# Latent attention: another order of work, mixes in pairs, a ring of eight probability chunks

## Chip, cores and metric

The kernel runs on one core of one Trainium2 chip. The metric is the device time in microseconds, as the median of several runs. Times inside the kernel come from one profiled execution.

## The reference

The reference is a two-layer backbone: layer 0 mixes tokens by windowed attention, layer 1 by multi-head latent attention, and each is followed by a mixture of experts. The change lies in the attention of layer 1 alone:

```
q = (rms_norm(c_q, q_norm) @ w_uq).reshape(B, n, 16, 64 + 32)     # rotary on the last 32
kv = (rms_norm(c_kv, kv_norm) @ w_ukv).reshape(B, n, 16, 64 + 64)
k_all = concat([k, kc]); v_all = concat([v, vc])                  # 1024 + 256 = 1280 keys
s = einsum('bqhd,bkhd->bhqk', q, k_all).astype(float32) * scale
p = softmax(s, axis=-1)
o = einsum('bhqk,bkhd->bqhd', p, v_all)
```

There are 16 heads, 1024 queries and 1280 keys.

## The kernel before

`stage_latent_attention` (L1034) gets the normalised latents (`cqT`, `ckvT`) and works through 16 steps. A step is one pair of heads and one half of the queries (512 of them); even and odd steps share a pair, so an odd step also prepares the keys of the next pair. The 1280 keys are ten chunks of 128. For each chunk c and head j of the pair there is a position i = 2c + j, so a step has 20 positions (`POS`).

At each position TensorE computes the scores of 128 keys by 512 queries as three products with split operands (`chunk`, L1222 to L1224, into `ps_b[j]`), and ScalarE takes the exponential into a slot of the ring `probs` (`exps`, L1320). `mix` (L1231) multiplies the probabilities of one chunk by the values, for both heads, into `ps_o`. VectorE sums the probabilities of head 0 (`add`, L1387 and L1390), GpSimd those of head 1 (L1139 and L1142). When a step has ended, `denominators` (L1239) turns the sums into column sums, and VectorE's `finish` takes their reciprocal (L1396) and multiplies the outputs by it (L1401).

Between these positions the next step s+1 is prepared:

- `project_q` (L1184): queries of the next step, four halves behind positions 1 to 4. VectorE rotates them in `turn` (L1353 to L1355), ScalarE copies and rounds them (L1301, L1308), VectorE computes the rest of the split (`rest_q`, L1361; `rest_k`, L1367 for keys in odd steps).
- `unit` (L1200): eight times a block of 128 queries against all 1280 keys, into the tile `ps_a`, of which VectorE takes the maximum (`maximum`, L1373). A unit waits for the maximum of the unit before, as both use the same PSUM tile; the first waits until both query projections have been read by `turn` and `copy_q`.
- `rows` (L1209): transposes four maxima columns into one row for each head; `row` (L1379, on VectorE) negates it and puts it into the queries as an extra row, so that `chunk` subtracts it. The chunk at position 0 or 1 of the next step waits for it.
- `project_k` (L1171): after even steps.

Nothing is reordered at run time: each engine runs the order written in its block, and the tables `UNIT_AT`, `ROWS_AT`, `MIX_AT`, `TAIL_AT` and `DENOM_AT` say behind which position TensorE does what. At one position the order is: chunk, tail mix of the step before, denominators of the step before, half a query projection, unit, mix, rows. The positions of the exponentials, copies and rounding on ScalarE and the order of the calls on VectorE (last loop of its block) are written out as well. `exps` waits until the chunk that last held its slot of the ring has been mixed and added.

Of the kernel before, what the change touches and what calls it, by code (L numbers as in the profile page):

```python
# [1033 lines left out]
def stage_latent_attention(nc, io, dr, const, cqT, ckvT, kT):  # L1034

    STEPS, CH, RING, POS = 16, NT_ALL, 6, 2 * NT_ALL
    PAIRS = B_HEADS // 2
    KQ, KV = B_QR // P, B_KVR // P  # L1040
    UN, ADDS = 8, CH - 1
    UNIT_AT = {6: (0, 0), 8: (0, 1), 9: (0, 2), 11: (0, 3), 13: (1, 0), 14: (1, 1), 16: (1, 2), 18: (1, 3)}
    ROWS_AT = {13: 0, 19: 1}
    MIX_AT = {6: 0, **{2 * c + 5: c for c in range(1, 8)}}
    TAIL_AT = {0: 8, 1: 9}
    DENOM_AT = 3

    with Stage(nc, "mla") as st:
        wq, wk = st.sb("wq", [P, KQ, 2, P]), st.sb("wk", [P, KV, 2, B_NOPE])
# [30 lines left out]
        with nc.Block() as block:  # L1080
# [71 lines left out]
            def _(pe):  # L1152
# [98 lines left out]
                for s in range(STEPS):  # L1251
                    nxt = s + 1 < STEPS
                    for i in range(POS):
                        chunk(s, i // 2, i % 2)
                        if s and i in TAIL_AT:
                            mix(s - 1, TAIL_AT[i])
                        if s and i == DENOM_AT:
                            denominators(s - 1)
                        if nxt and 1 <= i <= 4:
                            project_q(s + 1, (i - 1) // 2, (i - 1) % 2)  # L1260
                        if nxt and i in UNIT_AT:
                            unit(s + 1, *UNIT_AT[i])
                        if i in MIX_AT:
                            mix(s, MIX_AT[i])
                        if nxt and i in ROWS_AT:
                            rows(s + 1, ROWS_AT[i])
                    if s % 2 == 0 and s // 2 + 1 < PAIRS:
                        project_k(s // 2 + 1)
# [4 lines left out]
            @block.scalar  # L1273
            def _(act):
                for n in range(2):
                    for t in range(NT_ALL):
                        u = n * NT_ALL + t
                        act.wait_ge(v_full, u + 1)
                        nc.scalar.activation(v_all[:, t, n * HV:(n + 1) * HV, :], a_bank(u % 3).rearrange("p (h e) -> p h e", e=B_V),
                                             ACT.Copy).then_inc(v_read, 1)  # L1280

                def copy_k(p, n):
                    at, size = N_CUTS[n]
                    act.wait_ge(k_full, 3 * p + n + 1)
                    if p:
                        act.wait_ge(k_split, 2 * p)
                    for j in range(2):
                        nc.scalar.activation(kT[j][0:B_NOPE, at:at + size], a_bank(n)[j * B_NOPE:(j + 1) * B_NOPE, 0:size],
                                             ACT.Copy).then_inc(k_copied, 1)

                def round_k(p, j):
                    act.wait_ge(k_copied, 6 * p + 5 + j)
                    if p >= 2:
                        act.wait_ge(key_scored, 2 * POS * (p - 1))
                    nc.scalar.activation(k_hi[p % 2][j][0:B_QD, :], kT[j][0:B_QD, :], ACT.Copy).then_inc(k_rounded, 1)

                def copy_q(s, j):
                    act.wait_ge(q_full, 2 * s + j + 1)
                    if s:
                        act.wait_ge(q_split, 2 * s + j - 1)  # L1300
                    nc.scalar.activation(q_raw[j][0:B_NOPE, :], a_bank(j)[0:B_NOPE, :], ACT.Copy).then_inc(q_copied, 1)  # L1301

                def round_q(s, j):
                    act.wait_ge(q_copied, 2 * s + j + 1)
                    act.wait_ge(q_turning, 3 * (2 * s + j + 1))
                    if s >= 2:
                        act.wait_ge(key_scored, POS * (s - 1))
                    nc.scalar.activation(q_hi[s % 2][j][0:B_QD, :], q_raw[j][0:B_QD, :], ACT.Copy).then_inc(q_rounded, 1)  # L1308

                def exps(s, c, j):  # L1310
                    n = CH * s + c
                    act.wait_ge(key_scored, exp_at(s, c, j))
                    if n >= RING and j == 0:
                        act.wait_ge(mixed, n - RING + 1)
                        act.wait_ge(first_added, added_at(*divmod(n - RING, CH)))
                    if n >= RING and j == 1:
                        act.wait_ge(second_added, added_at(*divmod(n - RING, CH)))
                    if n < 4 and j == 0:
                        act.wait_ge(v_full, 2 * NT_ALL)
                    nc.scalar.activation(probs[:, n % RING, j, :], ps_b[j][:, :], ACT.Exp, scale=B_SCALE).then_inc(exp_done, 1)  # L1320

                for n in range(3):
                    copy_k(0, n)
                for j in range(2):
                    round_k(0, j)
                for j in range(2):
                    copy_q(0, j)
                for j in range(2):
                    round_q(0, j)
                for s in range(STEPS):  # L1330
                    nxt = s + 1 < STEPS
                    keys = s % 2 == 1 and nxt
                    for i in range(POS):
                        if keys and i < 3:
                            copy_k((s + 1) // 2, i)
                        exps(s, i // 2, i % 2)
                        if nxt and i in (2, 4):
                            copy_q(s + 1, i // 2 - 1)
                        if nxt and i in (4, 6):
                            round_q(s + 1, i // 2 - 2)  # L1340
                        if keys and i in (3, 5):
                            round_k((s + 1) // 2, i // 2 - 1)

            @block.vector
            def _(dve):
# [17 lines left out]
                def rest_k(p, j):  # L1363
                    dve.wait_ge(k_rounded, 2 * p + j + 1)
                    if p >= 2:
                        dve.wait_ge(key_scored, 2 * POS * (p - 1))
                    nc.vector.tensor_tensor(k_lo[p % 2][j][0:B_QD, :], kT[j][0:B_QD, :], k_hi[p % 2][j][0:B_QD, :], ALU.subtract).then_inc(k_split, 1)  # L1367
# [4 lines left out]
                        dve.wait_ge(row_full, 2 * s + j - 1)  # L1372
                    nc.vector.tensor_reduce(top[:, 4 * j + u:4 * j + u + 1], ps_a[:, 0:TALL], AX, ALU.max).then_inc(max_ready, 1)  # L1373

                def row(s, j):
                    dve.wait_ge(row_full, 2 * s + j + 1)
                    if s >= 2:
                        dve.wait_ge(key_scored, POS * (s - 1))
                    nc.vector.tensor_scalar(q_hi[s % 2][j][B_QD:B_QD + 1, :], ps_m[0:1, :], -1.0, None, ALU.mult).then_inc(row_ready, 1)  # L1379

                def add(s, c):
                    here, sum_at = (CH * s + c) % RING, acc[s % 2][0]
                    dve.wait_ge(exp_done, exp_at(s, c, 0))
# [25 lines left out]
                for j in range(2):  # L1409
                    for u in range(4):  # L1410
                        maximum(0, j, u)
                    row(0, j)
                for s in range(STEPS):
                    z, nxt = s + 1, s + 1 < STEPS
                    keys = s % 2 == 1 and nxt
                    if s:
                        add(s - 1, 9)
                    if nxt:
                        turn(z, 0)
                    add(s, 1)  # L1420
                    if s:
                        finish(s - 1)
                    if nxt:
                        turn(z, 1)
                    add(s, 2)
                    if nxt:
                        rest_q(z, 0)
                        maximum(z, 0, 0)
                        rest_q(z, 1)
                    add(s, 3)  # L1430
                    if keys:
                        rest_k(z // 2, 0)
                    if nxt:
                        maximum(z, 0, 1)
                    add(s, 4)
                    if keys:
                        rest_k(z // 2, 1)
                    if nxt:
                        maximum(z, 0, 2)
                        maximum(z, 0, 3)  # L1440
                    add(s, 5)
                    if nxt:
                        maximum(z, 1, 0)
                        row(z, 0)
                    add(s, 6)
                    if nxt:
                        maximum(z, 1, 1)
                        maximum(z, 1, 2)
                    add(s, 7)
                    if nxt:  # L1450
                        maximum(z, 1, 3)
                        row(z, 1)
                    add(s, 8)
                add(STEPS - 1, 9)
                finish(STEPS - 1)


# [890 lines left out]
```

## Time and profile before

| | |
|---|---|
| median of 3 runs | 4174.45 us (4169.91 to 4187.52) |
| profiled execution | 4168.1 us, span 4166.2 us |
| mean granted TensorE clock | 0.896 |
| stage of latent attention in the span | 2303 to 3073 us: 770 us, 18% |
| busy in that stretch | TensorE 700.84, VectorE 506.06, ScalarE 259.17, GpSimd 188.63 us |
| granted TensorE clock in that stretch | 0.93 |

The stage's 16 steps are much alike, so one even step and the last one are read in detail. A timeline row gives the start, the length and, in brackets, for how long the engine was idle before and what released it. Matmuls overlap, so what one costs is the distance from its start to the start of the next, not its length.

### The profile page before, as it was taken

Reading aid. Unit: us, or ns where it says so; the run is one execution under the profiler, and the core shown is the slowest. Engines: PE = TensorE matmul, PEld = TensorE weight load, DVE = VectorE, ACT = ScalarE, POOL = GpSimd, SP = SyncE. Lnnn points to the kernel's source line nnn. Section 1 sums busy time; section 2 is a strip of 40 time slices with the busy share of each in tenths; the row PEclk is TensorE's granted clock in tenths of the full one; section 3 lists DMA queues with packets and bytes.
Section 4 is the critical chain, followed back from the end, with each engine's and each line's share of the span. In section 5 each row is a group of like instructions: output and inputs, shape, how many; then the busy total and the mean of one; then the engine's idle time right before and its main releaser. Section 6 shows DMA issues by size and latency. Waiting matters only on the chain. (4 is left out here: it accounts for less than half of the span.)

```text
span 4166.2 us, 41786 instructions
## 1 busy us (share of the span) xinstructions
PE 3273.1 (79%) x13654; PEld 2134.9 (51%) x13654; DVE 2278.1 (55%) x2162; ACT 1526.0 (37%) x1526; POOL 819.3 (20%) x515
## 2 busy tenths in 40 slices
PE   4599799978549999995087899989979189999980
PEld 0256566644337777774053444444434177777760
DVE  0211344423437777774722666666633377777766
ACT  0100222211136666663222333333311166666652
POOL 0010000002122222220400222222222222222214
PEclk7699899989779999998598899999989599999995
DMA  9611232252169999995510000000032199999965
GB/s 385 234 57 47 65 105 89 90 185 101 42 230 355 359 360 360 361 357 212 204 53 17 8 11 11 12 16 11 6 113 106 73 346 357 361 363 359 360 261 181
DMA packets 154899, 751.87 MB, mean 180 GB/s; under 512 B 37680, under 2 KB 64368, under 8 KB 121168
## 3 DMA queue, kind: packets, MB, share of 16 engines
q1 hardware_dynamic: 127568, 651.50, 41.9%
q0 software_dynamic: 16688, 56.23, 3.7%
q10 hardware_dynamic: 10528, 42.67, 2.5%
q8 instruction: 64, 1.05, 0.1%
q14 instruction: 51, 0.42, 0.0%
HBM read 640.34 MB, written 115.25 MB: 181 GB/s over the span
## 5 line engine op out<-in xcount | busy, mean ns | idle before, releaser
L2092 DVE TENSOR_TENSOR moe_wd_lo<-moe_wd,moe_wd_hi 128x4096 fp32r<-128x4096 f32 x71 | 314.2, 4426 | 301.9 <-ACT moe_wd_hi L2024 301.9
L2024 ACT ACTIVATE moe_wd_hi<-moe_wd 128x4096 fp32r<-128x4096 f32 x71 | 257.5, 3627 | 342.7 <-DVE moe_y L2110 338.9
L1320 ACT ACTIVATE mla_probs<-mla_ps_b 128x512 f32<-128x512 f32 x320 | 189.8, 596 | 455.0 <-PE mla_ps_b L1224 449.6
L2092 DVE TENSOR_TENSOR moe_wg_lo<-moe_wg,moe_wg_hi 128x4096 fp32r<-128x4096 f32 x71 | 313.7, 4418 | 27.6 <-ACT moe_wg_hi L2024 27.5
L1949 PE MATMUL moe_ps_y<-moe_wd_hi,moe_aT_hi 128*128 128x512 f32 x568 | 233.3, 411 | 120.2 <-DVE moe_aT_lo L2092 120.2
L2092 DVE TENSOR_TENSOR moe_wu_lo<-moe_wu,moe_wu_hi 128x4096 fp32r<-128x4096 f32 x71 | 313.5, 4416 | 2.3 <-ACT moe_wu_hi L2024 2.3
L1937 POOL DMA_INDIRECT moe_rows<-scratch_h,moe_index x71 | 295.0, 4154 | 57.6 <-POOL moe_index L1934 57.6
L2024 ACT ACTIVATE moe_wu_hi<-moe_wu 128x4096 fp32r<-128x4096 f32 x71 | 258.1, 3636 | 74.6 <-DMA moe_wu<-in_moe_w_up 74.6
L1949 PE MATMUL moe_ps_g<-moe_wg_hi,moe_xT_hi 128*128 128x512 f32 x568 | 235.2, 414 | 42.5 <-DVE moe_xT_lo L2092 24.2
L2024 ACT ACTIVATE moe_wg_hi<-moe_wg 128x4096 fp32r<-128x4096 f32 x71 | 257.5, 3627 | 8.2 <-DMA moe_wg<-in_moe_w_gate 7.9
L1373 DVE TENSOR_REDUCE mla_top<-mla_ps_a 128x1 f32<-128x1280 f32 x128 | 190.6, 1489 | 115.6 <-PE mla_ps_a L1200 115.6
L1934 POOL COPY moe_index<-ff_tokens 128x1 int32 (+1 forms) x71 | 51.6, 727 | 974.9 <-PE moe_ps_x L1959 964.3
L1142 POOL TENSOR_TENSOR mla_acc<-mla_acc,mla_probs 128x512 f32<-128x512 f32 x128 | 163.4, 1276 | 406.1 <-ACT mla_probs L1320 406.1
L1949 PE MATMUL moe_ps_u<-moe_wu_hi,moe_xT_hi 128*128 128x512 f32 x568 | 230.5, 406 | 0.0
L1951 PE MATMUL moe_ps_g<-moe_wg_hi,moe_xT_lo 128*128 128x512 f32 x568 | 227.4, 400 | 0.0
L1950 PE MATMUL moe_ps_g<-moe_wg_lo,moe_xT_hi 128*128 128x512 f32 x568 | 227.4, 400 | 0.0
L1950 PE MATMUL moe_ps_y<-moe_wd_lo,moe_aT_hi 128*128 128x512 f32 x568 | 225.5, 397 | 0.0
L1951 PE MATMUL moe_ps_y<-moe_wd_hi,moe_aT_lo 128*128 128x512 f32 x568 | 225.4, 397 | 0.0
L1950 PE MATMUL moe_ps_u<-moe_wu_lo,moe_xT_hi 128*128 128x512 f32 x568 | 224.6, 395 | 0.0
L1951 PE MATMUL moe_ps_u<-moe_wu_hi,moe_xT_lo 128*128 128x512 f32 x568 | 224.5, 395 | 0.0
L742 ACT ACTIVATE wat_probs<-wat_ps_b 128x512 f32<-128x512 f32 x168 | 100.4, 598 | 280.6 <-PE wat_ps_b L669 167.9
L1231 PE MATMUL mla_ps_o<-mla_probs,mla_v_all 128*64 128x512 f32 x640 | 195.6, 694 | 1.7 <-DVE mla_outs L1401 1.7
(257 smaller groups left out, 6466.5 us busy)
## 6 DMA issues: line engine op xcount, KB each, us to landing
moe_wg<-in_moe_w_gate SPq DMA_DIRECT2D x71, 2048.0 KB, 11.3
moe_wu<-in_moe_w_up SPq DMA_DIRECT2D x71, 2048.0 KB, 11.5
moe_wd<-in_moe_w_down SPq DMA_DIRECT2D x71, 2048.0 KB, 8.9
mods_w<-in_ada_w SPq DMA_DIRECT2D x24, 2048.0 KB, 27.7
scratch_y<-moe_y ACTq DMA_DIRECT2D x71, 512.0 KB, 10.4
scratch_y<-wat_zeros SPq DMA_DIRECT2D x14, 1024.0 KB, 4.3
scratch_y<-wat_zeros SPq DMA_DIRECT2D x26, 512.0 KB, 2.7
out_x<-scratch_x SPq DMA_DIRECT2D x18, 512.0 KB, 4.7
```

The lines of the kernel that those rows point to most:

```text
L742: nc.scalar.activation(probs[s % 2][:, c, :], ps_b[n % 2][:, :], ACT.Exp, scale=A_SCALE).then_inc(exp_done, 1)
L1142: nc.gpsimd.tensor_tensor(sum_at[:, :], sum_at[:, :], probs[:, here, 1, :], ALU.add).then_inc(second_added, 1)
L1231: last = nc.tensor.matmul(ps_o[j * B_V:(j + 1) * B_V, :], v_all[:, c, 2 * (s // 2) + j, :], probs[:, (CH * s + c) % RING, j, :], start=(c ...
L1320: nc.scalar.activation(probs[:, n % RING, j, :], ps_b[j][:, :], ACT.Exp, scale=B_SCALE).then_inc(exp_done, 1)
L1373: nc.vector.tensor_reduce(top[:, 4 * j + u:4 * j + u + 1], ps_a[:, 0:TALL], AX, ALU.max).then_inc(max_ready, 1)
L1934: nc.gpsimd.tensor_copy(index[b][:, :], tokens[:, bass.ds(n, 1)]).then_inc(index_ready, 1)
L1937: pool.indirect_dma_start(rows[b][:, :], None, dr["h"], bass.IndirectOffsetOnAxis(index[b][:, :], 0)).then_inc(gathered[b], 16)
L1949: nc.tensor.matmul(out, hi[:, k, :], w_hi[:, k, at], start=(k == 0), stop=False)
L1950: nc.tensor.matmul(out, hi[:, k, :], w_lo[:, k, at], start=False, stop=False)
L1951: last = nc.tensor.matmul(out, lo[:, k, :], w_hi[:, k, at], start=False, stop=(k == chunks - 1))
L2024: nc.scalar.activation(flat(hi), flat(tile), ACT.Copy).then_inc(ready, 1)
L2092: nc.vector.tensor_tensor(flat(lo), whole, flat(hi), ALU.subtract).then_inc(split, 1)
```

## The change

- Mixes come in pairs behind positions 7, 11, 15 and 19 (before: one each behind 6, 7, 9, 11, 13, 15, 17, 19), and the two left over together behind position 1 of the next step (before: one behind 0, one behind 1).
- The ring of probability chunks has eight slots (before: six).
- The denominators of the step before come behind position 2 (before: 3).
- The units of the next step come behind positions 6, 8, 9, 11, 12, 14, 15, 17 (before: 6, 8, 9, 11, 13, 14, 16, 18).
- `row`, the negated copy of the maxima, is done by ScalarE, behind positions 14 and 19, and no longer by VectorE.
- On VectorE the finish of the step before comes ahead of the sum of chunk 1, and maxima and key splits stand in another order among the sums.

```diff
-    STEPS, CH, RING, POS = 16, NT_ALL, 6, 2 * NT_ALL
+    STEPS, CH, RING, POS = 16, NT_ALL, 8, 2 * NT_ALL
...
-    UNIT_AT = {6: (0, 0), 8: (0, 1), 9: (0, 2), 11: (0, 3), 13: (1, 0), 14: (1, 1), 16: (1, 2), 18: (1, 3)}
+    UNIT_AT = {6: (0, 0), 8: (0, 1), 9: (0, 2), 11: (0, 3), 12: (1, 0), 14: (1, 1), 15: (1, 2), 17: (1, 3)}
     ROWS_AT = {13: 0, 19: 1}
-    MIX_AT = {6: 0, **{2 * c + 5: c for c in range(1, 8)}}
-    TAIL_AT = {0: 8, 1: 9}
-    DENOM_AT = 3
+    MIX_AT = {7: (0, 1), 11: (2, 3), 15: (4, 5), 19: (6, 7)}
+    TAIL_AT = {1: (8, 9)}
+    DENOM_AT = 2
...
                         if s and i in TAIL_AT:
-                            mix(s - 1, TAIL_AT[i])
+                            for c in TAIL_AT[i]:
+                                mix(s - 1, c)
...
                         if i in MIX_AT:
-                            mix(s, MIX_AT[i])
+                            for c in MIX_AT[i]:
+                                mix(s, c)
...
+                def row(s, j):
+                    act.wait_ge(row_full, 2 * s + j + 1)
+                    if s >= 2:
+                        act.wait_ge(key_scored, POS * (s - 1))
+                    nc.scalar.activation(q_hi[s % 2][j][B_QD:B_QD + 1, :], ps_m[0:1, :], ACT.Copy, scale=-1.0).then_inc(row_ready, 1)
...
+                        if nxt and i in (14, 19):
+                            row(s + 1, i // 19)
...
-                def row(s, j):
-                    dve.wait_ge(row_full, 2 * s + j + 1)
-                    if s >= 2:
-                        dve.wait_ge(key_scored, POS * (s - 1))
-                    nc.vector.tensor_scalar(q_hi[s % 2][j][B_QD:B_QD + 1, :], ps_m[0:1, :], -1.0, None, ALU.mult).then_inc(row_ready, 1)
-
...
-                    add(s, 1)
                     if s:
                         finish(s - 1)
+                    add(s, 1)
                     if nxt:
                         turn(z, 1)
...
                     add(s, 3)
-                    if keys:
-                        rest_k(z // 2, 0)
                     if nxt:
                         maximum(z, 0, 1)
                     add(s, 4)
-                    if keys:
-                        rest_k(z // 2, 1)
                     if nxt:
                         maximum(z, 0, 2)
-                        maximum(z, 0, 3)
+                    if keys:
+                        rest_k(z // 2, 0)
                     add(s, 5)
                     if nxt:
+                        maximum(z, 0, 3)
                         maximum(z, 1, 0)
-                        row(z, 0)
                     add(s, 6)
                     if nxt:
                         maximum(z, 1, 1)
-                        maximum(z, 1, 2)
+                    if keys:
+                        rest_k(z // 2, 1)
                     add(s, 7)
                     if nxt:
+                        maximum(z, 1, 2)
+                    add(s, 8)
+                    if nxt:
                         maximum(z, 1, 3)
-                        row(z, 1)
-                    add(s, 8)
```

## Rows read from the trace of the kernel before

**Rows 1.** Waits of PE, 2303 to 3073 us: total us, times, longest.
```profile
PE mla_ps_a L1200 <- DVE mla_q_raw L1355: 41.9, 15, 2.9
PE mla_ps_a L1200 <- DVE mla_top L1373: 21.2, 22, 1.4
PE mla_ps_o L1231 <- DVE mla_outs L1401: 1.7, 1, 1.7
```

**Rows 2.** Timeline of PE, first half of an even step: start, us, instruction.
```profile
2598.99 1.88 PE L1184 MATMUL mla_ps_a<-layer_cqT,mla_wq 128*128 128x512 f32 x4
...
2601.50 1.08 PE L1239 MATMUL mla_ps_d<-mla_acc,all_ones 128*64 128x512 f32 x4
2602.51 1.98 PE L1184 MATMUL mla_ps_a<-layer_cqT,mla_wq 128*128 128x512 f32 x4
...
2611.24 1.41 PE L1200 MATMUL mla_ps_a<-mla_k_hi,mla_q_hi 96*128 96x512 f32 x3 [2.93 <-DVE mla_q_raw L1355]
```

**Rows 3.** Timeline of DVE, the same half step.
```profile
2600.91 0.69 DVE L1353 TENSOR_TENSOR mla_q_cos<-mla_ps_a,layer_rope_b 32x512 f32<-32x512 f32 x1 [5.76 <-PE mla_ps_a L1184]
...
2602.36 1.73 DVE L1355 TENSOR_TENSOR mla_q_raw<-mla_q_cos,mla_q_sin 32x512 f32<-32x512 f32 x1
...
2604.84 3.36 DVE L1396 RECIPROCAL mla_inv<-mla_ps_d 128x512 f32<-128x512 f32 x1
...
2608.96 0.69 DVE L1353 TENSOR_TENSOR mla_q_cos<-mla_ps_a,layer_rope_b 32x512 f32<-32x512 f32 x1
```

**Rows 4.** Stretches: width, PE busy (instructions), granted clock, DMA share, GB/s.
```profile
2317.67:2325.67 8.00, 6.58 (x26) 1.00 0.10 26
...
2610.80:2617.40 6.60, 6.16 (x14) 0.50 0.00 1
...
3047.50:3050.90 3.40, 3.40 (x8) 0.51 0.00 0
```

**Rows 5.** Timeline of all engines in the last step: mixes alone and in a row.
```profile
3060.83 0.50 PE L1222 MATMUL mla_ps_b<-mla_q_hi,mla_k_hi 97*128 97x512 f32 x1
...
3061.17 0.40 PE L1223 MATMUL mla_ps_b<-mla_q_lo,mla_k_hi 96*128 96x512 f32 x1
...
3061.64 0.40 PE L1222 MATMUL mla_ps_b<-mla_q_hi,mla_k_hi 97*128 97x512 f32 x1
...
3062.43 1.08 PE L1231 MATMUL mla_ps_o<-mla_probs,mla_v_all 128*64 128x512 f32 x4
...
3063.44 0.50 PE L1222 MATMUL mla_ps_b<-mla_q_hi,mla_k_hi 97*128 97x512 f32 x1
...
3066.38 0.14 PEld L1231 LDWEIGHTS mla_ps_o<-mla_probs,mla_v_all 128*64 128x64 f32 x2 [0.28 <-issue]
3066.81 0.14 PEld L1231 LDWEIGHTS mla_ps_o<-mla_probs,mla_v_all 128*64 128x64 f32 x2 [0.28 <-issue]
```

**Rows 6.** Timeline of DVE: a moved row, an add and a reduction behind it.
```profile
2592.95 0.68 DVE L1379 TENSOR_SCALAR mla_q_hi<-mla_ps_m 1x512 fp32r<-1x512 f32 x1 [0.73 <-PE mla_ps_m L1209]
...
2620.76 1.78 DVE L1390 TENSOR_TENSOR mla_acc<-mla_acc,mla_probs 128x512 f32<-128x512 f32 x1
2622.47 1.48 DVE L1373 TENSOR_REDUCE mla_top<-mla_ps_a 128x1 f32<-128x1280 f32 x1
```

**Rows 7.** Timeline of POOL (GpSimd) in the same step: adds of chunks 1, 2, 4.
```profile
2602.28 1.27 POOL L1139 TENSOR_TENSOR mla_acc<-mla_probs 128x512 f32<-128x512 f32 x1 [8.92 <-ACT mla_probs L1320]
2608.62 1.26 POOL L1142 TENSOR_TENSOR mla_acc<-mla_acc,mla_probs 128x512 f32<-128x512 f32 x1 [5.08 <-ACT mla_probs L1320]
...
2620.72 1.28 POOL L1142 TENSOR_TENSOR mla_acc<-mla_acc,mla_probs 128x512 f32<-128x512 f32 x1 [2.61 <-ACT mla_probs L1320]
```

**Rows 8.** Timeline of PE: units in an odd (2577) and an even step.
```profile
2577.50 0.85 PE L1200 MATMUL mla_ps_a<-mla_k_hi,mla_q_hi 96*128 96x512 f32 x3 [1.06 <-DVE mla_top L1373]
...
2618.58 0.74 PE L1200 MATMUL mla_ps_a<-mla_k_hi,mla_q_hi 96*128 96x512 f32 x3
...
2620.90 0.84 PE L1200 MATMUL mla_ps_a<-mla_k_hi,mla_q_hi 96*128 96x512 f32 x3 [0.90 <-DVE mla_top L1373]
```

More of the change, by code:

```diff
@@ L1329, in _ @@
                     round_q(0, j)
+                for j in range(2):
+                    row(0, j)
                 for s in range(STEPS):
@@ L1411, in _ @@
                         maximum(0, j, u)
-                    row(0, j)
                 for s in range(STEPS):
@@ L1447, in _ @@
                         maximum(z, 1, 1)
-                        maximum(z, 1, 2)
+                    if keys:
+                        rest_k(z // 2, 1)
                     add(s, 7)
                     if nxt:
+                        maximum(z, 1, 2)
+                    add(s, 8)
+                    if nxt:
                         maximum(z, 1, 3)
-                        row(z, 1)
-                    add(s, 8)
-                add(STEPS - 1, 9)
+                add(STEPS - 1, CH - 1)
                 finish(STEPS - 1)
```

## Prediction

> **What bounds the kernel now.** Only the stage of latent attention is touched, 2303 to 3073 us of the span, so everything is read there. I took the waits of TensorE first [rows 1]: in 770 us it sits idle for another engine 65 us in all, and three lines hold it: 15 waits for the rotated queries (41.9 us), 22 for a reduction (21.2 us), one for the outputs (1.7 us). TensorE executes in program order, so the stage is its work laid end to end plus these waits plus what a lowered clock costs. The timeline of one even step (s = 6, from about 2592 us) then shows that every step has two halves. The first runs from the first key chunk to unit(s+1, 0, 0), where TensorE waits 2.93 us for VectorE [rows 2]. In this half VectorE's chain is what ends last: from the start of the first turn at 2600.91 to the unit at 2611.24 are 10.33 us in which VectorE never rests [rows 2, 3]. The second half runs from that unit to the end of the step. There TensorE's own work ends last, but for places where a unit follows the one before too soon: each unit writes the same PSUM tile and must wait for the reduction of the one before.
>
> **The clock.** After the 2.93 us of idleness TensorE works at half clock: 0.50 granted from 2610.80 to 2617.40 us, which is the lower level, 1.2 GHz [rows 4]. Waits of up to 1.4 us in step 0 left it at 1.00, 2.4 GHz; after the 1.7 us wait for the outputs in the last step there is a stretch of 3.4 us at about 0.51 [rows 1, 4]. Half clock for 6.2 us of work costs some 3.1 us a step now.
>
> **Part 1: two mixes in a row.** A mix alone is read in the last step, where nothing else lies between [rows 5]. From a mix (3062.43) to the next chunk (3063.44) are 1.01 us. When mixes follow each other, weight loads come 0.43 us apart, two groups for a mix, so an added mix costs 0.86: 0.15 less. A chunk pass takes 0.235 us (0.47 for the two from 3061.17 to 3061.64), but 0.34 behind a mix (3060.83 to 3061.17), and the chunk ahead of a mix takes 0.79 where three passes make 0.70: 0.10 and 0.09 more. So a pair saves 0.15 + 0.10 + 0.09 = 0.34 us: one pair (the tail) in the first half, four in the second, 1.4 us.
>
> **Part 2: the first half.** The denominators move from behind chunk position 3 to behind position 2, ahead of the last half of the first query projection. The first turn waits for that projection, so they now stand before it: 1.01 us (2601.50 to 2602.51), 0.09 for the chunk that runs ahead of them, 0.10 because a projection behind them is 1.98 long and not 1.88 [rows 2]; less 0.34 for the tail pair: +0.86. The ring of eight delays no exponential (position c now needs the mix of c - 8, done some positions earlier).
>
> The negated row of maxima moves from VectorE to ScalarE. On VectorE it took 0.68 us and began 0.73 after its engine was free [rows 6]. In a step after an odd one, the second chunk needs that row; it had a mix between itself and the first chunk that covered the row, and the tail pair now stands behind it instead. Its cost lies between 0 and 0.7; I take 0.17 us, as the first chunk still covers most. After even steps the key projection hides it.
>
> VectorE's chain itself: turn, add, finish, turn becomes turn, finish, add, turn, the same instructions. The finish lasts from 2604.84 to 2608.96, 4.12 us [rows 3]. Before, the add stood ahead of it and met nothing. Now it begins 4.12 us later, when GpSimd's add of chunk 2 runs: that add begins at 2608.62 now [rows 7], and comes 1.1 us earlier against the turn because the denominators no longer lie before its chunk. So GpSimd covers 6.5 to 7.8 us after the first turn's start, and VectorE's add would begin at 7.3. Where these two meet, VectorE ends 0.54 after GpSimd: it took 1.78 instead of 0.69 at 2620.76, with GpSimd at 2620.72 [rows 6, 7]. That gives +0.28. The unit starts 0.86 + 0.28 = 1.13 us later after an even step and 1.30 later after an odd one, mean 1.2. TensorE has 1.1 us of work less between the projection and the unit, so its idle time grows from 2.93 to about 4.4 us. 14 steps: +17 us (step 0 has no tail, no denominators and no finish).
>
> The Trainium skill (SBUF — State Buffer, Who interferes with whom) says that a VectorE instruction with two SBUF inputs contends with a GpSimd instruction that reads SBUF, and that whichever starts first keeps the port for its whole length. The 1.78 us above agrees with it; by this rule an add that begins first loses nothing, which is rival C below.
>
> **Part 3: the second half.** Units stood behind positions 6, 8, 9, 11, 13, 14, 16, 18 and stand behind 6, 8, 9, 11, 12, 14, 15, 17; mixes no longer lie between most of them. Two units are at least 2.32 us apart (2618.58 to 2620.90: unit, reduction of 1.48, handover) [rows 6, 8]. By position, in an even step, with a chunk at 0.70, a unit at 0.57, a pair at 1.87:
> - 8 to 9 is as before, a wait of 0.9 to 1.0.
> - 9 to 11: the reduction of the unit behind 9 waits for VectorE's add of chunk 4, which meets GpSimd's (the 1.78 above), and ends 5.34 us after the unit behind 8 began (2622.47 + 1.48 - 2618.58) [rows 6, 8]. A mix lay in between and nothing was lost. Now two chunks follow alone: TensorE is there at 4.41 and may go at about 5.40. New wait: 1.0.
> - 11 to 12: the pair stands between, so nothing in even steps. In odd ones VectorE has a subtraction of the key split (1.5 us) ahead of this reduction, and it too meets GpSimd: a wait of 1.1, which replaces the one of 1.06 that odd steps have now for the other subtraction [rows 8].
> - 14 to 15: only a chunk between. The bare period gives 2.32 less 1.27 = 1.05; VectorE's add of chunk 6 begins within 0.1 us of GpSimd's and pushes it to 1.6. New wait: 1.6 (1.05 to 1.7).
> - 15 to 17: the pair covers it.
> So +2.6 of waits and some +0.3 where an instruction starts anew after one (0.84 for a unit's first passes instead of 0.74 [rows 8]), less 1.4 for four pairs: +1.6 us (0.4 to 2.0). 15 steps: +24 us.
>
> **Part 4: the rest.** In the last step the 1.7 us wait for the outputs mostly goes, because the denominators come a chunk earlier and the first pair later, and with it its low clock (1.6 us); pairs give 1.4 more: -4.5 (-2 to -6). The low clock of the other steps I leave as it is: a longer idle may hold more of the low stretch (down to -0.7 a step) or the fall may come later (up to +0.5). The moved row frees VectorE of 1.4 us a step, where it is not late. Outside the stage nothing changes.
>
> Sum: 17 + 24 - 4.5 = +36.5 us on the profiled execution's 4168.1, 4204.6. The median of the three runs, 4174.45, is 6.3 above it, so I predict 4211 us.
>
> **Rivals.**
> A. As summed: 4211, its own range 4198 to 4222. Chance 0.47.
> B. The new waits lower the clock too. The wait of 1.6 us at position 15 lies between 1.4, which did not, and 1.7, which did. Priced by the last step, 1.6 us in each of 15 steps: +24, 4235. Against it: no wait for a reduction has done so yet. Chance 0.15.
> C, not slower. The near ties fall the other way. Several of VectorE's operations begin within 0.1 us of GpSimd's: its third one of the first turn at 2602.36 against 2602.28, 1.73 us long where the second turn's takes 0.69 [rows 3, 7], and the adds of chunks 2 and 6. It decides where VectorE begins first by any margin: if GpSimd comes second in each, the first half loses 1.05 + 0.28 and the second some 0.7: 14 x 1.33 + 15 x 0.7 = 29 us back, +7, 4181, no difference to be measured. Against it: both sides of each tie hang on the same projection or chunk, which keeps their distance. Chance 0.20.
> D. C, and more of the low stretch falls into the idle time, 0.7 us x 14 = 10: 4171; half of this chance stands for more than that, down to 4150, as where several of the new waits fall short together. Chance 0.18.
> That the pairs don't save 0.34 us each, because something holds the second mix, I count inside A: each waits for an exponential four positions back.
>
> **From cases to numbers.** About 0.5%, 21 us, is what a measurement of this kernel can tell from no change. Slower: most of A and all of B, 0.60. Within: C, half of D, A's lower edge, 0.31. Faster: the other half of D, 0.09. The range takes from the priced case of D to just above B: 4170 to 4238.
>
> **What would show it.** Right: TensorE's waits for the rotated queries near 4.4 us each (sum about 62 us); waits for the reductions about 50 to 60 us in all, near 45 of them instead of 22, the longest 1.6; a pair followed by a chunk after 1.87 us; every step some 2.8 us longer than before; VectorE's add of chunk 1 longer than 0.9. Wrong: the waits for queries stay at 3 us, or the units behind 11 and 15 go without waiting. B shows as a second stretch at 0.50 in a step. What would break the sum most is another order of arrival at VectorE than I laid out, since four of its terms rest on it.

## The result and the profile after

| | before | after |
|---|---|---|
| median | 4174.45 us | 4222.59 us (4219.02 to 4227.44, 3 runs) |
| profiled execution | 4168.1 us | 4219.02 us |
| span | 4166.2 us | 4217.2 us |
| latent attention in the span | 770 us | 818 us |

The changed kernel takes 1.0107 times as long, with a 95% interval of 1.0076 to 1.0138. The stage alone is 48 us longer, so all but about 3 us of the difference lie there.

In the rows PE stands for TensorE, DVE for VectorE, ACT for ScalarE and POOL for GpSimd. TensorE's waits in the stage, which answer to [rows 1] (total, times, longest):

```profile
PE mla_ps_a L1200 <- DVE mla_q_raw L1367: 62.9, 15, 4.4
PE mla_ps_a L1200 <- DVE mla_top L1385: 56.8, 52, 1.6
```

Waits for the rotated queries grew from 41.9 to 62.9 us, those for reductions from 21.2 to 56.8, and the one for the outputs is gone. That is 55 us more of idleness, against some 27 us that the pairs were to save.

The same even step as before (s = 6), timeline of PE; the start of one row to the start of the next is what an instruction costs:

```profile
2612.93 0.60 PE L1209 MATMUL mla_ps_m<-all_ident,mla_top 128*1 128x128 f32 x4
2613.28 0.48 PE L1222 MATMUL mla_ps_b<-mla_q_hi,mla_k_hi 97*128 97x512 f32 x1
...
2614.39 0.47 PE L1222 MATMUL mla_ps_b<-mla_q_hi,mla_k_hi 97*128 97x512 f32 x1 [0.17 <-issue]
...
2619.76 1.08 PE L1239 MATMUL mla_ps_d<-mla_acc,all_ones 128*64 128x512 f32 x4
2620.76 1.98 PE L1184 MATMUL mla_ps_a<-layer_cqT,mla_wq 128*128 128x512 f32 x4
...
2633.42 0.92 PE L1200 MATMUL mla_ps_a<-mla_k_hi,mla_q_hi 96*128 96x512 f32 x3 [4.43 <-DVE mla_q_raw L1367]
...
2639.12 0.74 PE L1200 MATMUL mla_ps_a<-mla_k_hi,mla_q_hi 96*128 96x512 f32 x3
...
2641.45 0.85 PE L1200 MATMUL mla_ps_a<-mla_k_hi,mla_q_hi 96*128 96x512 f32 x3 [0.89 <-DVE mla_top L1385]
...
2644.56 0.86 PE L1200 MATMUL mla_ps_a<-mla_k_hi,mla_q_hi 96*128 96x512 f32 x3 [0.88 <-DVE mla_top L1385]
2645.35 1.94 PE L1231 MATMUL mla_ps_o<-mla_probs,mla_v_all 128*64 128x512 f32 x8
2647.22 0.50 PE L1222 MATMUL mla_ps_b<-mla_q_hi,mla_k_hi 97*128 97x512 f32 x1
...
2653.46 0.84 PE L1200 MATMUL mla_ps_a<-mla_k_hi,mla_q_hi 96*128 96x512 f32 x3 [1.58 <-DVE mla_top L1385]
2654.23 3.50 PE L1231 MATMUL mla_ps_o<-mla_probs,mla_v_all 128*64 128x512 f32 x8
2657.66 0.59 PE L1222 MATMUL mla_ps_b<-mla_q_hi,mla_k_hi 97*128 97x512 f32 x1
...
2663.20 0.60 PE L1209 MATMUL mla_ps_m<-all_ident,mla_top 128*1 128x128 f32 x4
```

The pair at 2645.35 costs 1.87 us to the next chunk. The pair at 2654.23, behind the longest wait, costs 3.43. The reason is the granted clock (width, PE busy, clock, DMA share, GB/s):

```profile
2654.60:2657.60 3.00, 3.00 (x8) 0.50 0.00 0
```

VectorE in the same step, which answers to [rows 3] and [rows 6]:

```profile
2622.79 0.69 DVE L1365 TENSOR_TENSOR mla_q_cos<-mla_ps_a,layer_rope_b 32x512 f32<-32x512 f32 x1 [10.94 <-PE mla_ps_a L1184]
...
2624.24 1.74 DVE L1367 TENSOR_TENSOR mla_q_raw<-mla_q_cos,mla_q_sin 32x512 f32<-32x512 f32 x1
2626.00 3.36 DVE L1402 RECIPROCAL mla_inv<-mla_ps_d 128x512 f32<-128x512 f32 x1
...
2630.00 1.10 DVE L1393 TENSOR_TENSOR mla_acc<-mla_probs 128x512 f32<-128x512 f32 x1
2631.14 0.69 DVE L1365 TENSOR_TENSOR mla_q_cos<-mla_ps_a,layer_rope_b 32x512 f32<-32x512 f32 x1
```

And GpSimd, which answers to [rows 7]:

```profile
2624.16 1.26 POOL L1139 TENSOR_TENSOR mla_acc<-mla_probs 128x512 f32<-128x512 f32 x1 [11.06 <-ACT mla_probs L1328]
2629.30 1.26 POOL L1142 TENSOR_TENSOR mla_acc<-mla_acc,mla_probs 128x512 f32<-128x512 f32 x1 [3.87 <-ACT mla_probs L1328]
```

And ScalarE, which now negates the second row of maxima; the chunk at 2614.39 comes right behind it:

```profile
2613.56 0.58 ACT L1316 ACTIVATE mla_q_hi<-mla_ps_m 1x512 fp32r<-1x512 f32 x1 [1.80 <-PE mla_ps_m L1209]
```

From the last row of maxima of one step (L1209) to the first unit, and from there to the last row of the next step, each step splits into its two halves. With the starts read in this way for all steps:

| | before | after | difference, all steps |
|---|---|---|---|
| first half after an odd step | 18.92 us | 20.50 us | |
| first half after an even step (with the key projection) | 23.22 us | 24.40 us | +19 us (14 steps) |
| second half, step 0 | 25.3 us | 28.1 us | |
| second half, other even steps | 27.4 to 27.7 us | 29.8 to 30.7 us | |
| second half, odd steps | 28.6 to 29.2 us | 29.8 to 31.6 us | +33 us (15 steps) |
| last step, from its row to the end | 38.0 us | 34.5 us | -3.5 us |

These sum to +48.5 us, the stage's growth. Only the second half varies from step to step, and it does so with how often and where the clock falls.

### The profile page after: what moved, and what is told of

Same layout as the page of the kernel before. It is cut to its first block and busy times, and to the rows that moved or that the text cites. A ratio compares the mean times of both kernels' runs of the same rounds, so it can differ in the third digit from the quotient of the medians.

```text
span 4217.2 us, 41782 instructions
## 1 busy us (share of the span) xinstructions
PE 3269.9 (78%) x13654; PEld 2149.4 (51%) x13654; DVE 2291.9 (54%) x2130; ACT 1544.5 (37%) x1558; POOL 824.6 (20%) x515
## 5 line engine op out<-in xcount | busy, mean ns | idle before, releaser
L1200 PE MATMUL mla_ps_a<-mla_k_hi,mla_q_hi 96*128 96x512 f32 (+1 forms) x384 | 115.5, 413 | 134.7 <-DVE mla_top L1385 69.5
```

Source lines behind the costliest of these rows:

```text
L1200: last = nc.tensor.matmul(ps_a[:, at:at + size], q_hi[s % 2][j][0:B_QD, u * P:(u + 1) * P], k_hi[p % 2][j][0:B_QD, at:at + size], start=Tr ...
```

## The experiments

All times stand beside the kernel before, run on the same chip in the same job; the expectations were written before each run. The changed kernel itself ran only in the first job. The kernel before varied between the jobs (4169 to 4176 us), so a difference against the changed kernel is good to some 5 us.

### The denominators' place

```diff
-    DENOM_AT = 2
+    DENOM_AT = 3
```

> The changed kernel with one part undone: the denominators stand behind position 3 again. My theory: the first half of a step is set by VectorE's chain, which starts when the first query projection ends; 1.0 us of denominators now stand ahead of that projection, so the chain starts 1.1 to 1.2 us earlier again, VectorE's add of chunk 1 begins ahead of GpSimd's and takes 0.69 instead of 1.10, and TensorE's wait for the rotated queries falls from 4.43 to about 3.0 us. 14 steps at -1.4 are -20; more of the low clock falls on work again (+10 at most). So 4203 to 4213 beside 4222.6 for the changed kernel. Rival: the loss of the first half comes from VectorE's new order (finish ahead of the add) and not from the denominators' place: then 4222 and no shorter first half.

Measured: 4184.15 us, ratio 1.0025 (1.0014 to 1.0036). TensorE's waits:

```profile
PE mla_ps_a L1200 <- DVE mla_top L1385: 60.0, 54, 1.6
PE mla_ps_a L1200 <- DVE mla_q_raw L1367: 40.2, 15, 2.8
```

The first half is 1.63 us shorter (18.86 and 22.77 us), 0.2 more than I expected, and VectorE's add of chunk 1 takes 0.68 us. But the whole gain is 38 us where 10 to 20 were expected. The rest is clock, and I had its sign wrong: I expected more low clock on work. TensorE's work at the lower level fell from 103 to 59 us in the stage (added up from the granted clock), worth about 22 us. Units of an even and of an odd step (0.50 is 1.2 GHz, 1.00 is 2.4 GHz):

```profile
2526.10:2532.10 6.00, 6.00 (x14) 0.50 0.00 0
2578.50:2584.50 6.00, 5.46 (x23) 1.00 0.01 3
```

Both units come after the same 2.8 us of idleness; behind the first the clock is low, behind the second it isn't, and so in each later pair of steps. So an idle time of this size may or may not lower the clock. The same holds for the wait of 1.58 us behind 15. It stands in all 15 steps here as in the changed kernel, where a short stretch of low clock follows it in 12 of them; here one follows in only two. In a later step:

```profile
2646.51 0.86 PE L1200 MATMUL mla_ps_a<-mla_k_hi,mla_q_hi 96*128 96x512 f32 x3 [1.58 <-DVE mla_top L1385]
```

```profile
2644.00:2652.00 8.00, 6.42 (x29) 1.00 0.00 0
```

Undoing the denominators' move alone gives back most of what the change loses, and more than half of that through the clock.

### VectorE's order around the finish

```diff
+                    add(s, 1)
                     if s:
                         finish(s - 1)
-                    add(s, 1)
```

> The changed kernel with VectorE's add of chunk 1 ahead of the finish again, nothing else. My theory: the add then meets nothing and takes 0.69 instead of 1.10, so TensorE's wait for the rotated queries falls from 4.43 to about 4.1 us: 4 to 6 us in all, 4216 to 4220. Rival: the order on VectorE is what the first half lost: the wait falls to about 3 us and the kernel to 4200 or below.

Measured: 4220.24 us, ratio 1.012 (1.010 to 1.014), which can't be told from the changed kernel's. The wait shows it, with 58.8 us in all instead of 62.9:

```profile
PE mla_ps_a L1200 <- DVE mla_q_raw L1367: 58.8, 15, 4.1
```

The add takes 0.69 us again and every first half is 0.3 us shorter. The order by itself is worth this much and no more.

### The units' places

```diff
-    UNIT_AT = {..., 14: (1, 1), 15: (1, 2), 17: (1, 3)}
+    UNIT_AT = {..., 14: (1, 1), 16: (1, 2), 18: (1, 3)}
```

> The changed kernel with the last two units behind positions 16 and 18, as before, instead of 15 and 17. My theory: the wait of 1.58 us for a reduction, two positions after the unit behind 14, goes, and one of 0.4 to 0.9 comes behind 18 in its place, as two chunks stand between: -1.0 x 15 = -15 us. With the long wait gone, TensorE's second low-clock stretch (3.4 us, in most steps) goes too, another 1.7 us where it was: -15 to -20. Sum 4185 to 4195 beside 4222.6. Rival: the short stretches of low clock come from something else, such as the two waits of 0.88 us near the step's middle: then they stay, and the kernel gets to 4208 only.

Measured: 4196.65 us, ratio 1.0049 (1.0032 to 1.0065), 26 us below the changed kernel.

```profile
PE mla_ps_a L1200 <- DVE mla_q_raw L1367: 62.9, 15, 4.4
PE mla_ps_a L1200 <- DVE mla_top L1385: 39.0, 52, 1.0
```

The 1.58 us wait became one of 0.17 to 0.64 behind 18. With it the second stretch of low clock left all steps; those behind the 4.43 us wait stayed. So the second stretch needed that wait, and the two of 0.88 us, which are still there, don't bring it; that the wait alone isn't enough, denom3 showed. The time lies 1.65 us above the range. This gain and the 38 us of denom3 make more than the 48 us that the change loses, so the two can't be added.

### The ring

```diff
-    STEPS, CH, RING, POS = 16, NT_ALL, 8, 2 * NT_ALL
+    STEPS, CH, RING, POS = 16, NT_ALL, 6, 2 * NT_ALL
```

> The changed kernel with the ring of six slots instead of eight. My theory: the ring changes nothing, since with pairs behind 7, 11, 15, 19 and 1 each exponential that writes a slot comes at least two positions after the mix of the slot's last chunk even with six: 4222.6 within 0.2%. Rival: six slots hold the exponentials back behind the pairs (VectorE's or GpSimd's sums release a slot late), and each pair then costs a wait of ScalarE of 0.5 us or more: 4240 or above.

Measured: 4223.05 us, ratio 1.0112 (1.0089 to 1.0135): the ring of eight does nothing here for better or worse.

### Pairs alone, in the kernel before

```diff
-    STEPS, CH, RING, POS = 16, NT_ALL, 6, 2 * NT_ALL
+    STEPS, CH, RING, POS = 16, NT_ALL, 8, 2 * NT_ALL
-    MIX_AT = {6: 0, **{2 * c + 5: c for c in range(1, 8)}}
-    TAIL_AT = {0: 8, 1: 9}
+    MIX_AT = {7: (0, 1), 11: (2, 3), 15: (4, 5), 19: (6, 7)}
+    TAIL_AT = {1: (8, 9)}
```

> The kernel before with one part of the change alone: mixes in pairs, with the ring of eight. My theory: each pair saves 0.34 us (27 us in all), but the mixes also lay between units and covered their reductions; without them new waits come behind 11, 14 and 18, of 0.5 to 0.9 us each. First half about -0.2, second half +0.5 to +1.2: 4174 to 4190, beside 4174.5 for the kernel before. Rival: pairs are a plain gain and the loss comes from the other parts: 4147 to 4155.

Measured: 4181.32 us, ratio 1.0011 (1.0002 to 1.0021).

```profile
PE mla_ps_a L1200 <- DVE mla_top L1375: 47.3, 62, 2.3
PE mla_ps_a L1200 <- DVE mla_q_raw L1357: 41.9, 15, 2.9
```

62 waits for reductions instead of 22, 26 us more: they eat the 27 us of the pairs (0.34 us each, five in each of 16 steps). In even steps they lie behind 9, 11, 14 and 18, as laid out. In five of the seven odd steps the one behind 11 is 2.3 us long, in the other two the one behind 9 is 1.9. The mixes between the units weren't only work, they were cover.

The row on ScalarE, and the new order of maxima and key splits on VectorE, were not run by themselves.

### Without GpSimd's reads

```diff
-                        nc.gpsimd.tensor_tensor(sum_at[:, :], probs[:, here - 1 if here else RING - 1, 1, :], probs[:, here, 1, :], ALU.add)
+                        nc.gpsimd.memset(sum_at[:, :], 1.0)
...
-                        nc.gpsimd.tensor_tensor(sum_at[:, :], sum_at[:, :], probs[:, here, 1, :], ALU.add)
+                        nc.gpsimd.tensor_tensor(sum_at[:, 0:8], sum_at[:, 0:8], probs[:, here, 1, 0:8], ALU.add)
```

> The changed kernel in which GpSimd's sums are cut to 8 of 512 columns (the first of each step fills the sum with ones), so head 1's denominators are left out; everything else and all waits stand. It takes GpSimd's reads away while VectorE adds. My theory: VectorE loses 0.4 to 1.1 us wherever its add meets GpSimd's. Without that the first half shortens by 1.05 + 0.4 in 14 steps (-20), the wait of 1.58 us falls to 1.05, the odd steps' wait of 0.98 goes and the one behind 11 falls from 0.88 to about 0.35: -1.5 a step on the mean (-23); the second low stretches go (-15). Sum 4160 to 4180 beside 4222.6. Rival: these meetings lie beside other waits and their price is hidden: then above 4205.

Measured: 4133.36 us, ratio 0.990 (0.9881 to 0.9919), 89 us below the changed kernel, 42 below the one before, and 27 below the expected range.

```profile
PE mla_ps_a L1200 <- DVE mla_q_raw L1367: 42.2, 15, 3.0
PE mla_ps_a L1200 <- DVE mla_top L1385: 29.4, 45, 0.9
```

Not all of this is the stage's. From the last row of maxima ahead of step 0 to the end of the last finish are 748 us instead of 819, 72 less. The other 17 us lie behind the stage, where the edit touches nothing: from its end to the end of the program are 1079 us, against 1093 to 1099 in every other run. Head 1's denominators are left out, so wrong values reach the mixture of experts, which chooses experts by them, and it works through 34 blocks of tokens instead of 35. One row for each block's result, in the changed kernel and in this one:

```profile
L2114 DVE COPY moe_y<-moe_ps_y 128x512 f32<-128x512 f32 x35 | 23.9, 681 | 13.0 <-PE moe_ps_y L1955 13.0
L2114 DVE COPY moe_y<-moe_ps_y 128x512 f32<-128x512 f32 x34 | 23.3, 687 | 15.0 <-PE moe_ps_y L1955 15.0
```

The 72 us are what GpSimd's long sums cost the changed kernel, whose waits of TensorE all name VectorE and not GpSimd. The first half is 1.48 us shorter, as expected to 0.03. The waits for reductions fall by 27 us, somewhat more than expected, and the one of 1.58 became 0.9. In all the waits fall by 48 us (62.9 + 56.8 less 42.2 + 29.4). The rest, some 24 us, is again clock: the work at the lower level falls from 103 to 56 us, as the second stretch goes and the main one is 3.4 us long in 11 of 14 steps, where it was 6.8 in 10 of 14. So meetings of VectorE and GpSimd stand on the path. The Trainium skill (SBUF — State Buffer, Who interferes with whom) says that a VectorE instruction with two SBUF inputs contends with a GpSimd instruction that reads SBUF. This run agrees: with GpSimd reading 8 columns no VectorE sum takes more than 0.72 us, and up to 1.82 us in the changed kernel.

### The finish ahead of the first turn

```diff
-    DENOM_AT = 2
+    DENOM_AT = 0
...
-                    if nxt:
-                        turn(z, 0)
                     if s:
                         finish(s - 1)
+                    if nxt:
+                        turn(z, 0)
                     add(s, 1)
```

> The changed kernel with the denominators behind position 0 and VectorE's finish ahead of its first turn, into the time in which it was idle before that turn. My theory: the finish (4.1 us) is what makes VectorE's chain between the first query projection and the next unit long; outside it the chain is bounded by the second projection, so the unit comes about 7.2 us after the first turn's start instead of 10.6, TensorE's wait for the rotated queries falls from 4.43 to about 1 us and no longer lowers the clock. -3.5 to -3.7 in 14 steps is -50, less low clock is -20 to -35. Sum 4135 to 4155 beside 4222.6. Rival: the finish only moves the wait, as the denominators or the outputs' product now hold VectorE when the first projection is ready: then a gain below 20 us.

Measured: 4142.17 us, ratio 0.9924 (0.9906 to 0.9943).

```profile
PE mla_ps_a L1200 <- DVE mla_top L1385: 58.4, 53, 1.6
PE mla_ps_a L1200 <- DVE mla_q_raw L1367: 13.9, 15, 0.9
```

First halves of 16.59 and 20.88 us, 3.9 and 3.5 shorter, make 52 us over 14 steps. The work at the lower clock falls from 103 to 37 us, which makes another 33. Both parts of the edit are in this, as the finish can't come so early without the denominators. VectorE was idle for 10.94 us before the first turn (2622.79 above; 5.76 in the kernel before [rows 3]), and a finish of 4.1 us fits there. The second row of maxima, for which the second chunk waited (2614.39 above), is covered too, by the denominators between the two chunks.

The same part in the kernel before:

```diff
-    DENOM_AT = 3
+    DENOM_AT = 1
...
-                    if nxt:
-                        turn(z, 0)
-                    add(s, 1)
                     if s:
                         finish(s - 1)
+                    if nxt:
+                        turn(z, 0)
+                    add(s, 1)
```

> The kernel before with one part only: denominators behind position 1 and VectorE's finish ahead of its first turn; single mixes, ring of six and units as before. My theory: first half 2.1 us shorter in 14 steps (-29), TensorE's wait for the queries about 1 us and the low clock gone (-40 to -47): 4098 to 4115 beside 4174.5 for the kernel before. Rival as for early_finish: 4155 or above.

Measured: 4147.72 us, ratio 0.9930 (0.9907 to 0.9954): faster, but 33 us short of the range.

```profile
PE mla_ps_a L1200 <- DVE mla_top L1373: 31.1, 15, 2.8
PE mla_ps_a L1200 <- DVE mla_q_raw L1355: 13.8, 15, 0.9
```

The first half is 16.59 and 20.88 us, 2.3 shorter where 2.1 was expected. The second half is what I hadn't worked out again. TensorE reaches the units earlier, VectorE doesn't: in even steps the unit behind 9 waits 1.41 us instead of 0.9, and in odd steps, where the old order puts a key split ahead of the second reduction, that wait is 2.82 us. Both now lower the clock:

```profile
2566.56 1.44 PE L1200 MATMUL mla_ps_a<-mla_k_hi,mla_q_hi 96*128 96x512 f32 x3 [2.82 <-DVE mla_top L1373]
...
2612.87 0.86 PE L1200 MATMUL mla_ps_a<-mla_k_hi,mla_q_hi 96*128 96x512 f32 x3 [1.41 <-DVE mla_top L1373]
```

```profile
2613.80:2616.80 3.00, 3.00 (x7) 0.50 0.00 0
```

So VectorE's later key splits, a part of the change, may well be worth something once the first half is short: with them (early_finish) no odd step waits longer than 1.58 us, and the wait behind 9 is 0.88. That they alone do this is not shown, as early_finish also differs in the pairs, the units' places and the denominators'.

### Units and pairs in step with each other

Added to early_finish:

```diff
-    UNIT_AT = {6: (0, 0), 8: (0, 1), 9: (0, 2), 11: (0, 3), 12: (1, 0), 14: (1, 1), 15: (1, 2), 17: (1, 3)}
+    UNIT_AT = {6: (0, 0), 7: (0, 1), 9: (0, 2), 11: (0, 3), 12: (1, 0), 14: (1, 1), 16: (1, 2), 17: (1, 3)}
-    MIX_AT = {7: (0, 1), 11: (2, 3), 15: (4, 5), 19: (6, 7)}
+    MIX_AT = {6: (0, 1), 11: (2, 3), 16: (4, 5), 19: (6, 7)}
```

> The same as early_finish, and units behind 6, 7, 9, 11, 12, 14, 16, 17 with pairs of mixes behind 6, 11, 16 and 19, so that each pair of units one position apart has a pair of mixes between. My theory: the wait of 1.58 us goes, three waits of 0.3 to 0.9 are left, and the low clock goes from the stage's steps: some 30 to 45 us below early_finish, 4095 to 4120. Rival: two chunks between units cost 0.9 us each however they are placed, and the clock still falls: then 4125 to 4140.

Measured: 4102.40 us, ratio 0.9829 (0.9811 to 0.9848).

```profile
PE mla_ps_a L1200 <- DVE mla_top L1385: 29.2, 59, 0.9
```

```profile
2310.00:2999.00 689.00, 640.67 (x2448) 1.00 0.04 12
```

No wait passes 0.95 us, and the clock stays at its upper level, 2.4 GHz, from 2310 us to the end of the stage. The same with single mixes:

```diff
-    MIX_AT = {6: (0, 1), 11: (2, 3), 16: (4, 5), 19: (6, 7)}
+    MIX_AT = {6: (0,), 7: (1,), 9: (2,), 11: (3,), 13: (4,), 15: (5,), 16: (6,), 19: (7,)}
```

> early_spaced with single mixes: one behind each of 6, 7, 9, 11, 13, 15, 16 and 19, so that every two units have a mix between them (the tail pair stays). My theory: four pairs a step give 1.4 us, but a single mix between units covers their reduction, and early_spaced still waits 1.4 us in even steps and 2.5 in odd ones for reductions. So the two about cancel: TensorE's waits for reductions fall from 29 us to below 12, its work grows by 20: 4090 to 4110 beside 4102.4. Rival: pairs are worth their full saving once the order is good: 4118 to 4125.

Measured: 4111.19 us, ratio 0.9859 (0.9842 to 0.9875).

```profile
PE mla_ps_a L1200 <- DVE mla_top L1385: 21.8, 22, 1.0
```

The time is just above the expected range, and the waits for reductions fell only to 21.8 us, not below 12: one of 0.99 stands behind 7, where a single mix and a chunk are too little, and odd steps have another behind 17. In seven steps the denominators also wait 0.34 us for GpSimd's last sum. In this order the four pairs are worth 7 us, read from the stage (699 against 706 us), about a third of the 20 that 0.34 us each would make.

Last, VectorE's sums and key splits one place later, added to early_spaced:

```diff
                     if nxt:
                         maximum(z, 0, 1)
+                        maximum(z, 0, 2)
                     add(s, 4)
                     if nxt:
-                        maximum(z, 0, 2)
+                        maximum(z, 0, 3)
+                    add(s, 5)
                     if keys:
                         rest_k(z // 2, 0)
-                    add(s, 5)
                     if nxt:
-                        maximum(z, 0, 3)
                         maximum(z, 1, 0)
+                        maximum(z, 1, 1)
                     add(s, 6)
                     if nxt:
-                        maximum(z, 1, 1)
+                        maximum(z, 1, 2)
+                    add(s, 7)
                     if keys:
                         rest_k(z // 2, 1)
-                    add(s, 7)
-                    if nxt:
-                        maximum(z, 1, 2)
-                    add(s, 8)
                     if nxt:
                         maximum(z, 1, 3)
+                    add(s, 8)
```

> early_spaced with VectorE's sums of chunks 4 to 7 and the key splits one place later among its reductions, which the ring of eight allows. My theory: the 0.9 us waits come where an add that meets GpSimd's stands right ahead of a reduction; moved behind it, the add delays only the next one. Some waits go (the one of 0.86 behind 14, and 0.94 in odd steps), others of 0.2 to 0.9 come where the add now lands: 4090 to 4108 beside 4102.4. Rival: the order among adds and reductions matters by more than the meetings, and the odd steps' key split now delays a unit by 1.5 us and lowers the clock: 4115 or above.

Measured: 4082.55 us, ratio 0.9788 (0.9771 to 0.9804): the fastest of all, 2.1% below the kernel before, and below my range.

```profile
PE mla_ps_a L1200 <- DVE mla_top L1385: 14.2, 47, 1.6
PE mla_ps_a L1200 <- DVE mla_q_raw L1367: 13.8, 15, 0.9
```

Second halves are 24.4 us in odd steps as in even ones, 2.3 and 0.7 below early_spaced; beside the 0.9 us for the rotated queries only waits of 0.2 to 0.4 are left. (The 1.6 lies ahead of the first step.)

## Why the prediction was right

The forecast was 4211 us, slower by 36.5; measured were 4222.6, slower by 48. The waits came where they were laid out, but what the clock would do was not foreseen, and two terms of the sum were too small.

- **Pairs: right in size.** A pair costs 1.87 us to the next chunk (2645.35 to 2647.22).
- **First half: right, +19 for +17.** The wait for the rotated queries is 4.43 us where about 4.4 was forecast, and VectorE's add of chunk 1 meets GpSimd's and takes 1.10 (0.97 was in the sum). The wait for the negated row was under-sized: from the first chunk to the second are 1.11 us instead of the 0.78 from 2629.40 to 2630.18 in the kernel before, 0.33 and not 0.17. Undoing the denominators' move gave back 1.63 us a step, all of the growth; undoing VectorE's order gave 0.3.
- **Second half: the waits right, the clock not.** 52 waits and 56.8 us where near 45 and 50 to 60 were forecast, the longest 1.6, at the places named. But the half grew by 33 us and not 24 (the sum's own terms, 2.6 + 0.3 - 1.4, make 1.5 a step and not 1.6, so 23; its 5.34 us from unit to reduction is 5.37 by the rows, which changes nothing). The step that failed is the one that left the low clock of these steps as it is. The work done at the lower level, summed over the stage's steps from the granted clock, went from 88 to 103 us, which at half speed costs 7.5 us. Two things happened. The main stretch of low clock holds less work behind a longer idle time, 62 us instead of 88: that is 0.9 us a step gained, where at most 0.7 was allowed for. And rival B came true in 12 of 15 steps, with a second stretch of 3.4 us, 41 us of work in all. So B was no case of its own beside A, but a part of it, and the time fell between the two.
- **A smaller miss in the same half.** A wait costs more than its idle time: 0.16 us ahead of the unit (last section) and 0.12 in it (0.79 us from 2644.56 to 2645.35, against 0.67 from 2624.20 to 2624.87 in the kernel before). For 30 more waits that makes an estimated 8 us, where the sum had 4.5. With this, the growth of the waits (35.6 us, under the 39 laid out), the clock's 7.5 and the pairs' 20 us saved, 31 of the 33 us are accounted for.
- **Last step: -3.5 for -4.5.**
- **Rival C didn't happen.** The third operation of the first turn still begins 0.08 us behind GpSimd's (2624.24 against 2624.16) and takes 1.74. I had priced all ties going the other way at 29 us. short_pool bounds this from above: it takes away every meeting and not only the ties, and the stage fell by 72 us, clock included.
- **Rival D** needed C.

What stays open is what makes the clock fall at a given wait. The runs give examples on both sides and no rule: in denom3, 2.8 us of idleness in every step lowered it in every other one; 1.58 us lowered it in 12 of 15 steps of the changed kernel and in 2 of 15 of denom3; 1.41 us lowered it in before_early and 1.42 us did not in the kernel before [rows 1, 4].

## What to carry to other kernels

In a program-ordered engine, work that stands between two dependent instructions is cover for the latency between them; before it is grouped to save its fixed cost, the gaps that it filled have to be filled with something else, and here they took back all that the pairs saved (pairs_only). Work out the chain on the other engine between a producer and its consumer, and move out of it what fits into idle time elsewhere: the finish ahead of the first turn was worth 80 us beside the changed kernel, against 38 for undoing the move that lost most. And when one stretch is made shorter, the order of the next must be worked out again, as before_early shows. A variant that leaves out part of the result has to be compared inside its own stage: in short_pool the wrong values changed the work behind it by some 17 us.

## What the hardware showed that I hadn't expected

- Short waits cost twice on TensorE where they lower the clock. A stretch of low clock cost 1.6 us (the pair at 2654.23 took 3.43 instead of 1.87) behind a wait of 1.58, and units16, which took that wait away, gained 26 us where the waits fell by 18.
- A VectorE sum that began behind one of GpSimd's ended 0.54 us behind it and took up to 1.8 us instead of 0.69. Where VectorE began first, by 0.11 us (2461.15 against 2461.26 in spaced_lag), it kept its 0.68 us and GpSimd's took 1.72 instead of 1.27. Cutting GpSimd's sums to 8 columns shortened the stage by 72 us, moving the finish and the denominators by 84. In spaced_lag the sums still meet, but almost nothing waits for them.
- A wait costs a little more than its idle time: from the unit at 2639.12 to the one at 2641.45 are 2.33 us, of which the unit and a chunk make 1.28, so 1.05 for an idle time of 0.89.
